# Differential-attention scores as three passes of 64 rows instead of two passes of 128 rows

**Trace summary.** One profiled execution on the slowest core, in us unless ns is written; L12 is line 12 of the kernel. 1 busy time (PEld: TensorE's weight loads), 2 busy tenths in 40 slices (PEclk: granted clock), 3 DMA queues, 4 the chain that ended last, 5 costly groups with the idle time before them and its releaser, 6 DMA issues.

```text
span 529.6 us, 7514 instructions
## 1 busy us (share of the span) xinstructions
PE 511.7 (97%) x2776; PEld 424.8 (80%) x2776; DVE 269.9 (51%) x650; ACT 250.5 (47%) x614; POOL 105.8 (20%) x91
## 2 busy tenths in 40 slices
PE   6899999999999999999988999999999999999995
PEld 6799997888878887888875666678788887888884
DVE  3656002465675566445446687656555385443332
ACT  5454213466476466556565675644454463221211
POOL 3410303030112110212033243222201252000000
PEclk9999999999999999999999999999999999999998
DMA  8730005130101110110111010111000653332222
GB/s 295 228 123 2 1 15 143 41 74 6 40 10 33 40 41 0 41 40 9 34 41 27 14 41 1 40 41 41 0 1 0 144 176 120 102 132 84 80 79 79
DMA packets 41300, 32.57 MB, mean 61 GB/s; under 512 B 18544, under 2 KB 35888, under 8 KB 41264
## 3 DMA queue, kind: packets, MB, share of 16 engines
q1 hardware_dynamic: 38960, 27.89, 18.7%
q10 hardware_dynamic: 2304, 4.20, 2.1%
HBM read 27.40 MB, written 4.19 MB: 60 GB/s over the span
## 4 chain that ended last, share of the span: by engine, by line
PE 85%; ACT 4%; DVE 4%; issue 3%; DMA 2%; POOL 2%; SPq 0%; DVEq 0%; POOLq 0%; ACTq 0%
PE proj L1164 39%; PE scores L1263 14%; PE proj L1134 10%; PE scores L1183 7%; PE banks L1204 6%; PE banks L1194 3%; PE scores L1228 2%; PE banks L1246 2%; PE banks L1236 1%; PE scores L1107 1%; DVE k_stack L961 1%; DMA pre_g<-in_pre_norm_g 1%; DMA w_raw<-in_w_in 1%; ACT k_stack L762 1%; PE banks L1213 1%
## 5 line engine op out<-in xcount | busy, mean ns | idle before, releaser
L1164 PE MATMUL proj<-hT_hi,w_hi 128*128 128x512 f32 x336 | 90.0, 401 | 0.8 <-DVE k_stack L961 0.6
L1164 PE MATMUL proj<-hT_lo,w_hi 128*128 128x512 f32 x336 | 90.6, 402 | 0.0
L622 POOL TENSOR_TENSOR w_lo<-w_raw,w_hi 128x1024 fp32r<-128x1024 f32 x21 | 51.0, 2430 | 195.4 <-ACT w_hi L711 195.4
L1164 PE MATMUL proj<-hT_hi,w_lo 128*128 128x512 f32 x336 | 89.2, 400 | 0.0
L1164 PEld LDWEIGHTS proj<-hT_hi,w_hi 128*128 128x128 f32 x336 | 60.3, 188 | 15.0 <-issue 1.9
L1164 PEld LDWEIGHTS proj<-hT_hi,w_lo 128*128 128x128 f32 x336 | 60.8, 188 | 13.7 <-issue 1.9
L1164 PEld LDWEIGHTS proj<-hT_lo,w_hi 128*128 128x128 f32 x336 | 59.9, 188 | 13.2 <-issue 1.9
L1016 DVE CUSTOM_DVE_ANT_0 weights<-scores,dist_b 128x128 f32<-128x128 f32 (+7 forms) x64 | 45.9, 755 | 47.2 <-PE scores L1183 47.0
L782 ACT ACTIVATE weights<-weights,small 128x128 f32<-128x128 f32 (+7 forms) x64 | 49.0, 767 | 14.0 <-DVE small L1016 14.0
L792 ACT ACTIVATE weightsT<-banks 128x512 f32<-128x512 f32 (+3 forms) x48 | 23.5, 490 | 51.4 <-PE banks L1194 51.4
L1183 PE MATMUL scores<-k_stack,q_stack 128*128 128x512 f32 (+3 forms) x192 | 41.9, 353 | 0.0
(11 more groups left out here) (106 smaller groups left out, 724.7 us busy)
## 6 DMA issues: line engine op xcount, KB each, us to landing
w_raw<-in_w_in SPq DMA_DIRECT2D x13, 512.0 KB, 3.9
x_in<-in_x SPq DMA_DIRECT2D x8, 512.0 KB, 5.5
w_raw<-in_w_in SPq DMA_DIRECT2D x16, 256.0 KB, 3.6
x_res<-in_x SPq DMA_DIRECT2D x8, 512.0 KB, 4.4
out<-y_out ACTq DMA_DIRECT2D x16, 256.0 KB, 2.2
wv_raw<-in_w_in SPq DMA_DIRECT2D x2, 640.0 KB, 7.4
wo_early<-in_w_out SPq DMA_DIRECT2D x4, 256.0 KB, 4.5
w_raw<-in_w_out SPq DMA_DIRECT2D x4, 256.0 KB, 6.5
```

Of the source, the lines that this page charges most:

```text
L622: nc.gpsimd.tensor_tensor(w_lo[:, n % SPLIT], w_raw[:, n % RAW], w_hi[:, n % SPLIT].bitcast(F32), ALU.subtract).then_inc(w_lo_ready, 1)
L1164: last = nc.tensor.matmul(to, w[:, slot, k, :], h[:, k, HALF * half:HALF * half + HALF], start=(p == 0 and k == first), stop=(p == PIECES ...
```

**Starting point.**

| what | value |
|---|---|
| time, median of 3 runs | 531.4 us |
| span of the profiled execution | 529.6 us |
| PE busy | 511.7 us (97%) |
| DVE / ACT / POOL busy | 269.9 / 250.5 / 105.8 us |
| granted TensorE clock | 0.9 or more in all 40 slices |
| L1183 in the chain that ended last | 6.6% of the span |
| L1183 matmuls | 192, 41.9 us busy |
| copies of k: L762 ACT, L961 DVE | 32 each, 18.9 and 22.0 us |
| copies of q: L754 ACT, L956 DVE | 16 each, medians 592 and 688 ns |

**Task.**

```python
for i in range(t // B_QBLOCK):                 # 8 blocks of 128 queries
    q0, kl = i * B_QBLOCK, (i + 1) * B_QBLOCK
    s = jnp.einsum('bqhnd,bshnd->bhnqs', q[:, q0:q0 + B_QBLOCK], k[:, :kl]) * scale   # n: map, d = 64
    s = jnp.where(allowed, s - slopes * dist, NEG_INF)
    p = jax.nn.softmax(s, axis=-1)
    attn = p[:, :, 0] - lam * p[:, :, 1]
    outs.append(jnp.einsum('bhqs,bshe->bqhe', attn, v[:, :kl]))
```

**Change tried.** Each head now keeps q high and q low as two plain tiles of 128 rows: map 0 in rows 0 to 63, map 1 in rows 64 to 127. The same holds for k, which has two places, used by head parity. A chunk of up to 512 keys takes three passes (high by high, low by high, high by low), and in each pass a matmul of 64 rows for map 0 is followed by one for map 1 on the other row half, into another PSUM bank. The product of the two low parts is dropped. Copies out of PSUM become one per half and part. With the second place for k, head h waits for the scores of head h-2 and no longer for those of head h-1.

```diff
-            if kind == "kB" and head and ("b_scores", head * TILES - 1) not in steps:
+            if kind == "kB" and head > 1 and ("b_scores", (head - 1) * TILES - 1) not in steps:
                 held.append((n, half))
...
-                            act.wait_ge(b_scored, 2 * TILES * head)
-                        for m in range(2):
-                            own = slice(HEAD_DIM * m, HEAD_DIM * (m + 1))
-                            for part in (own, slice(HEAD_DIM * (1 - m), HEAD_DIM * (2 - m))):
-                                nc.scalar.activation(k_hi[part, m, tokens], source[own, :],
-                                                     ACT.Copy).then_inc(stack_hi, 1)
+                        if head > 1:
+                            act.wait_ge(b_scored, 2 * TILES * (head - 1))
+                        nc.scalar.activation(k_pair[:, head % 2, 0, tokens], source, ACT.Copy).then_inc(stack_hi, 1)
...
-                            for part in (own, other):
-                                nc.vector.tensor_tensor(k_lo[part, m, tokens], source[own, :],
-                                                        k_hi[own, m, tokens].bitcast(F32),
-                                                        ALU.subtract).then_inc(stack_lo, 1)
+                        k_hi, k_lo = k_pair[:, head % 2, 0, tokens], k_pair[:, head % 2, 1, tokens]
+                        nc.vector.tensor_tensor(k_lo, source, k_hi.bitcast(F32), ALU.subtract).then_inc(stack_lo, 1)
...
-                    for m in range(2):
-                        if u:
-                            pe.wait_ge(b_biased, 2 * u - 1 + m)
-                        for first in range(0, keys, HALF):
-                            width = min(HALF, keys - first)
-                            for which, k in enumerate((k_hi, k_lo)):
+                    rows = slice(P * block_, P * block_ + P)
+                    q_hi, q_lo = q_pair[head]
+                    k_hi, k_lo = k_pair[:, head % 2, 0], k_pair[:, head % 2, 1]
+                    for first in range(0, keys, HALF):
+                        width = min(HALF, keys - first)
+                        for p, (q, k) in enumerate(((q_hi, k_hi), (q_lo, k_hi), (q_hi, k_lo))):
+                            for m in range(2):
+                                if u and first == 0 and p == 0:
+                                    pe.wait_ge(b_biased, 2 * u - 1 + m)
+                                part = slice(HEAD_DIM * m, HEAD_DIM * (m + 1))
                                 last = nc.tensor.matmul(scores[:, 1024 * m + first:1024 * m + first + width],
-                                                        q_stack[head][m][:, P * block_:P * block_ + P],
-                                                        k[:, m, first:first + width],
-                                                        start=(which == 0), stop=(which == 1))
-                        last.then_inc(b_scored, 1)
+                                                        q[part, rows], k[part, first:first + width],
+                                                        start=(p == 0), stop=(p == PASSES - 1))
+                                if p == PASSES - 1 and first + width == keys:
+                                    last.then_inc(b_scored, 1)
```

More of the change, by code:

```diff
@@ L241, in hybrid_layer @@
     v_shift = place("v_shift", 116, [P, TILES, P])
-    k_stack = place("k_stack", 120, [P, 2, 2, SEQ], F32R)
-    k_hi, k_lo = k_stack[:, 0], k_stack[:, 1]
+    k_pair = place("k_pair", 120, [P, 2, 2, SEQ], F32R)
     kT_A = place("kT_A", 136, [P, CHUNK + SEQ])
@@ L254, in hybrid_layer @@
     q_places = [164.25, 168.25, 172.25, 176.25, 156.25, 160.25]
-    q_stack = [[place(f"q_stack{h}{m}", q_places[b], [P, SEQ], F32R) for m, b in enumerate(pair)]
-               for h, pair in enumerate([(0, 1), (2, 3), (1, 4), (3, 5)])]
+    q_pair = [[place(f"q_pair{h}{low}", q_places[b], [P, SEQ], F32R) for low, b in enumerate(pair)]
+              for h, pair in enumerate([(0, 1), (2, 3), (1, 4), (3, 5)])]
     out_B = place("out_B", 164.25, [P, B_HEADS, SEQ])
@@ L449, in stack_count @@
     def stack_count(n, half):
-        parts = [2 if UNITS[m][0] == "qB" else 4 for m in STACKED]
-        at = STACKED.index(n)
-        return 2 * sum(parts[:at]) + parts[at] * (half + 1)
+        return 2 * STACKED.index(n) + half + 1
     turned_users = [s for s in SCHEDULE
@@ L751, in _ @@
                     if kind == "qB":
-                        for m in range(2):
-                            own = slice(HEAD_DIM * m, HEAD_DIM * (m + 1))
-                            nc.scalar.activation(q_stack[head][m][own, tokens], source[own, :], ACT.Copy,
-                                                 scale=SCALE / slope_b(head)).then_inc(stack_hi, 1)
+                        nc.scalar.activation(q_pair[head][0][:, tokens], source, ACT.Copy,
+                                             scale=SCALE / slope_b(head)).then_inc(stack_hi, 1)
                     elif kind == "kB":
-                        if head:
-                            act.wait_ge(b_scored, 2 * TILES * head)
-                        for m in range(2):
-                            own = slice(HEAD_DIM * m, HEAD_DIM * (m + 1))
-                            for part in (own, slice(HEAD_DIM * (1 - m), HEAD_DIM * (2 - m))):
-                                nc.scalar.activation(k_hi[part, m, tokens], source[own, :],
-                                                     ACT.Copy).then_inc(stack_hi, 1)
+                        if head > 1:
+                            act.wait_ge(b_scored, 2 * TILES * (head - 1))
+                        nc.scalar.activation(k_pair[:, head % 2, 0, tokens], source, ACT.Copy).then_inc(stack_hi, 1)
                     elif kind == "kA":
@@ L950, in _ @@
                     dve.wait_ge(stack_hi, stack_count(n, half))
[L951 to L959, removed]
-                            for part in (own, other):
-                                nc.vector.tensor_tensor(k_lo[part, m, tokens], source[own, :],
-                                                        k_hi[own, m, tokens].bitcast(F32),
-                                                        ALU.subtract).then_inc(stack_lo, 1)
+                    if kind == "qB":
+                        q_hi, q_lo = q_pair[head]
+                        nc.vector.scalar_tensor_tensor(
+                            q_lo[:, tokens], source, SCALE / slope_b(head), q_hi[:, tokens].bitcast(F32),
+                            ALU.mult, ALU.subtract).then_inc(stack_lo, 1)
+                    else:
+                        k_hi, k_lo = k_pair[:, head % 2, 0, tokens], k_pair[:, head % 2, 1, tokens]
+                        nc.vector.tensor_tensor(k_lo, source, k_hi.bitcast(F32), ALU.subtract).then_inc(stack_lo, 1)
                 elif step == "gate":
```

**Predicted.** TensorE was taken to bound the kernel; 531.4 - 8.75 (streams) + 9.2 (switches) - 1.5 (stores) + 0.5 (later scores) gave about 530.8 us, with the likeliest time put at 530.2 us, range 525.5 to 535.

**After the run.** Run time went up by 0.65%.

The kernel after takes 535.3 us (median of 4 runs, 533.79 to 535.48) against 531.4 us before: ratio 1.0065, interval 1.0051 to 1.0078, so 3.9 us slower. Three of the four runs lie between 535.2 and 535.5 us; 533.79 us stands alone. The profiled execution spans 533.6 us. PE is busy for 515.0 us (97%), VectorE for 244.2 us and ScalarE for 233.3 us, which is 26 and 17 us less than before. The copies of q and k alone went from 33.0 to 11.0 us on VectorE (before: 22.0 us for k and 11.0 us for q).

What follows compares the result with a forecast made beforehand.

Steps and rivals of the forecast that it cites:

- What bounds: Where the change acts, TensorE bounds the kernel, busy for 97% of the span, so the sum is one of its time.
- Streams: Group B's scores: half-height row halves run side by side, six streams cost three instead of four, 8.75 us off 35.0 us.
- Switches: TensorE going to half-height scores and back: 0.25 to 0.33 us a unit, 8 to 10.6 us over 32 units.
- Stores: Copies on ScalarE and VectorE: 64 of 96 go away, only TensorE's waits near them can shrink, 1.5 us off.
- Later scores of map 0: Map 0's scores finish at a unit's end, not half way, so VectorE starts each block later: 0.5 us added.

**Why the prediction was wrong.**

The forecast was 530.2 us with a range up to 535 us; measured were 535.3 us, slower by 3.9 us. The main cause is a line of the schedule for which the prediction had no term. With a second place for k, the first half of the k of heads 1 and 2 is copied out one unit earlier (a unit is one head's work on one block of 128 queries). There ScalarE's copy stands behind the exponentials of a unit, and VectorE's copy, which needs it, stands ahead of that unit's mix, the step that combines the two maps. The mix then starts 1.1 us later, and TensorE, which needs it for its transposes, idles. With only the old rule for holding k put back, the changed kernel took 531.7 us, ratio to before 1.0003 (0.9994 to 1.0013): 3.6 us of the 3.9 us were gone.

- **What bounds.** I said that TensorE bounds the kernel and that the sum is one of its time. That held: it is busy for 97% of the span before and after.
- **Streams.** I expected the two row halves to run side by side and a quarter of 35.0 us, 8.75 us, to go. They do: over 8 blocks, six pairs of 64-row matmuls took 1.60 us, six 128-row ones in their place 1.39 us, and the eight full ones of before 1.85 us. The Trainium skill says the same in TensorE: Matmul & The Clock Gate, Part 3: matmuls in different row groups run at the same time. The trace agrees, six pairs costing six streams and 0.21 us more.
- **Switches.** I put going to half height and back at 8 to 10.6 us for 32 units. It is 9 to 9.8 us by the changed kernel with each pair of 64-row matmuls replaced by one of 128 rows (medians of 525.5 us against 535.3 us; upper runs of 526.3 us against 535.4 us, lowest ones of 524.7 us against 533.8 us), and 9.9 us by the kernel before with one matmul of each unit cut to 64 rows (541.4 us against 531.5 us). That is about 0.3 us a unit, and it takes the whole gain of the streams. The Trainium skill, TensorEngine Tiling (Array Packing), Key Properties, says that changing the tiling mode drains the engine; these two runs agree, at that price. Its parts were off, though: the 64-row scores themselves take 0.21 us more, where I estimated 0.05 to 0.13 us on the way in, and the work right behind them 0.15 to 0.20 us, where I had 0.20 us.
- **Stores: the step that failed.** I took 1.5 us off, because 64 of 96 copies go away and the engines that do them have slack, so that the waits near them could only shrink. Some did: TensorE's waits for copies of k and q (0.6 and 0.2 us) and one for VectorE in group A (1.4 us) are gone. But a copy that remains was moved in front of a mix that TensorE waits for. The wait of the transposes for the mix rose from 0.7 to 4.4 us, and the old rule brings it back to 2.2 us. Against the 1.5 us that I took off, the moved copies cost 3.6 us. (The 27 us of VectorE that I let go were too many: its copies fell by 22 us, from 33.0 to 11.0 us. The 1.5 us did not rest on that.)
- **The clock, which I had no term for.** Behind one of these waits, 2.34 us of idle TensorE, the granted clock fell to 0.50 (1.2 GHz), and the same instructions took 6.74 us where they take 5.23 us at 1.00. In that trace it is 1.5 us of the 3.6 us; the kernel's lowest run, 533.79 us, may have been without it, which no trace shows.
- **Later scores of map 0.** I added 0.5 us. That looks too small. In the kernel before, letting VectorE wait for both maps costs 3.5 us (535.0 us), with 2.8 us of waits for the mix in four units. With the old rule for k the changed kernel waits in the same four units, 2.2 us in all where the kernel before waits 0.7 us: an estimated 1.5 us. What the lateness costs within the change was not measured alone and stays open. It is part of the balance that comes to 531.7 us.

By subtraction, with 535.3 us less 9 to 9.8 us for the switches and 3.6 us for the moved copies, an estimated 522 us is left: streams and fewer copies, with the late scores counted in, were worth some 9 to 10 us. That is a remainder and was not measured. The switches took about all of it, and the moved copies came on top. That the sum without the moved copies comes to 531.7 us, near the 530.8 us it was added up to, looks in part like luck: by the waits, too little was put down both for the copies that went away and for the late scores.

**What to carry to other kernels.**

Price a change of matmul height as a fixed cost for each visit, here about 0.3 us net, and pack enough streams into each visit to pay for it: with the work right behind it, a unit of 8 blocks went from 3.12 to 3.00 us in the traces, one of 1 block from 1.37 to 1.60 us. When a buffer is doubled, look at which transfers may start earlier and at what they are then queued in front of; copies on engines with slack are free only where they do not stand ahead of a step that the busy engine needs. And count a stall of the matmul engine at more than its length where the clock falls behind it.

**What the runs showed of the hardware that was not expected.**

After 2.34 us without a matmul the granted clock of the changed kernel went from 1.00 to 0.50 for a few microseconds (0.83, 0.50 and 0.82 over three stretches of 2 us), though TensorE was busy throughout these; after 1.26 us in the same place, with the old rule for k, it stayed at 1.00. The kernel without half-height scores had a wait of 2.5 us there, and its clock fell too, to 0.51. In the kernel before the granted clock is below 0.9 only in the last of the 40 slices of its profile.

A single 64-row matmul among full ones, with no pair to run beside, pays 0.31 us a visit, as much as six to twelve of them in pairs (0.28 to 0.31 us). TensorE's weight loading idled for 0.37 us before the load of that 64-row tile, and for 0.25 us before the next full-height one.
